# State-space copies on a second queue, with parity semaphores and 512-byte pieces

## What was changed

ScalarE issues the copies out of the preceding tiles and of own tile 0, right after its last eviction; the other copies out and all copies in stay with SyncE. Each buffer has its own semaphores, so copy out i waits for copy in i-2. `XT` and `yT` keep the four 64-element pieces of a step together (512 bytes) in place of 64 elements at a time (128 bytes). VectorE's bias sums stand ahead of the output maps `Om`. Of the conversions on GpSimd's queue, `f1` is cast after preceding tile 1, d00 to d10 follow tiles 2 to 5, and d11 and d12 come after the last cast of tile 0.

```
+    def by_step(t):
+        return t.rearrange("p j f -> p (j f)").rearrange("p (s j c) -> p s j c", s=8, j=4)
+    def copied(i):
+        return S_xt[i % 2], 16 * (i // 2 + 1)
+    def chunks_out(engine, i, XT):
+        engine.wait_ge(A_xt, 4 * i + 4)
+        if i >= 2:
+            engine.wait_ge(L_u[i % 2], 16 * (i // 2))
+        engine.dma_start(out=xt_d[i % 2].rearrange("s p j c -> p s (j c)"),
+                         in_=by_step(XT).rearrange("p s j c -> p s (j c)")).then_inc(S_xt[i % 2], 16)
-        def chunks_out(i, XT):
-            sync.wait_ge(A_xt, 4 * i + 4)
-            if i:
-                sync.wait_ge(L_u, 16 * i)
-            sync.dma_start(out=xt_d[i % 2].rearrange("s p j c -> p j s c"),
-                           in_=XT.rearrange("p j (s c) -> p j s c", c=64)).then_inc(S_xt, 16)
...
-            sync.dma_start(out=yT(tt).rearrange("p j (s c) -> p j s c", c=64),
-                           in_=y_d[tt % 2].rearrange("(s h) (q j) c -> (h q) j s c", h=16, j=4)).then_inc(L_yt, 16)
+            sync.dma_start(out=by_step(yT(tt)).rearrange("p s j c -> p s (j c)"),
+                           in_=y_d[tt % 2].rearrange("(s h) (q j) c -> (h q) s (j c)", h=16, j=4)).then_inc(L_yt, 16)
...
-                    if 0 <= k + LEAD < NTILES:
-                        chunks_out(k + LEAD, XT_prev[k + LEAD])
...
-            if i in (2, 4, 6):
-                convert(("d", 0, i // 2 - 1))
+            if i == 1:
+                cast(("f", 1))
+            if 2 <= i <= 5:
+                convert((("d", 0, 0), ("d", 0, 1), ("d", 0, 2), ("d", 1, 0))[i - 2])
...
-                cast(("f", 1))
...
-        convert(("d", 1, 0))
         g.wait_ge(E_x, 4 * NTILES)
-        cast(("f", 0))
-        convert(("d", 1, 1), ("d", 1, 2))
-        cast(("f", 2))
+        cast(("f", 0), ("f", 2))
...
                 cast(*[(k, fc) for fc in range(1, 6) for k in "gu"])
+                convert(("d", 1, 1), ("d", 1, 2))
...
                     xB_out(i - 1, q, XT_prev[i - 1])
+                    if q == 3:
+                        chunks_out(a, i - 1, XT_prev[i - 1])
...
+        v.wait_ge(E_bias, 2)
         v.wait_ge(L_g, 16)
+        for g in range(8):
+            v.scalar_tensor_tensor(out=biasT[:, g, :], in0=bank(("bias", g // 4))[:, (g % 4) * 128:(g % 4 + 1) * 128],
+                                   scalar=lnbT[:, g:g + 1], in1=bsb[:, g, :], op0=M, op1=A).then_inc(V_bias, 1)
+        v.wait_ge(V_bias, 8)
...
```

More of the change, by code:

```diff
@@ L266, in build_program @@
     S_o = [sem(f"S_o{b}") for b in range(4)]
-    S_xt, L_u, S_ye, L_yt, S_k, L_T = sem("S_xt"), sem("L_u"), sem("S_ye"), sem("L_yt"), sem("S_k"), sem("L_T")
+    S_ye, L_yt, S_k, L_T = sem("S_ye"), sem("L_yt"), sem("S_k"), sem("L_T")
+    S_xt = [sem(f"S_xt{i}") for i in range(2)]
+    L_u = [sem(f"L_u{i}") for i in range(2)]
     C = [sem(f"C{s}") for s in range(NSLOT)]
@@ L549, in sp_program @@
         sync.dma_start(out=dcol[0:16, :], in_=k_d[:, :]).then_inc(L_ws, 16)
-        def chunks_out(i, XT):
-            sync.wait_ge(A_xt, 4 * i + 4)
-            if i:
-                sync.wait_ge(L_u, 16 * i)
-            sync.dma_start(out=xt_d[i % 2].rearrange("s p j c -> p j s c"),
-                           in_=XT.rearrange("p j (s c) -> p j s c", c=64)).then_inc(S_xt, 16)
         def chunks_in(i, U):
-            sync.wait_ge(S_xt, 16 * (i + 1))
+            sync.wait_ge(*copied(i))
             if NU <= i < NTILES:
@@ L563, in chunks_in @@
             sync.dma_start(out=U.rearrange("p g c -> p (g c)"),
-                           in_=xt_d[i % 2].rearrange("s (h q) j c -> (s h) (q j c)", q=8)).then_inc(L_u, 16)
+                           in_=xt_d[i % 2].rearrange("s (h q) j c -> (s h) (q j c)", q=8)).then_inc(L_u[i % 2], 16)
         def chunks_back(tt):
@@ L636, in sp_program @@
                 keep("v", 0)
-        chunks_out(NTILES, XT_own(0))
         chunks_in(NTILES, U_own(0))
@@ L669, in sp_program @@
             if tt == 0:
-                chunks_out(NTILES + 1, XT_own(1))
+                chunks_out(sync, NTILES + 1, XT_own(1))
                 chunks_in(NTILES + 1, U_own(1))
@@ L677, in sp_program @@
                 if fc == 0 and 0 < tt < LAST:
-                    chunks_out(NTILES + tt + 1, XT_own(tt + 1))
+                    chunks_out(sync, NTILES + tt + 1, XT_own(tt + 1))
             for h in range(2):
@@ L862, in R @@
             free(kq)
-            pe.wait_ge(L_u, 16 * (i + 1))
+            pe.wait_ge(L_u[i % 2], 16 * (i // 2 + 1))
             for gi in range(8):
@@ L1120, in xB_out @@
             a.wait_ge(E_x, 4 * i + j + 1)
-            a.activation(out=XT[:, j, :].rearrange("p (s n c) -> p n s c", n=4, c=16),
+            a.activation(out=by_step(XT)[:, :, j, :].rearrange("p s (n c) -> p n s c", c=16),
                          in_=bank(("x", i, j)).rearrange("p (n s c) -> p n s c", s=8, c=16), func=AF.Copy).then_inc(A_xt, 1)
@@ L1131, in Y_out @@
             a.wait_ge(E_y, 4 * tt + q + 1)
-            a.wait_ge(S_xt, 16 * (NTILES + tt + 1))
+            a.wait_ge(*copied(NTILES + tt))
             a.activation(out=Ye(tt)[:, 8 * q:8 * q + 8, :], in_=bank(("Y", tt, q)).rearrange("p (g c) -> p g c", c=64),
@@ L1140, in gelu_glu @@
                 a.activation(out=XT_own(tt)[:, j, :].rearrange("p (n s c) -> p n s c", s=8, c=16),
-                             in_=yT(tt)[:, j, :].rearrange("p (s n c) -> p n s c", n=4, c=16),
+                             in_=by_step(yT(tt))[:, :, j, :].rearrange("p s (n c) -> p n s c", c=16),
                              func=AF.Gelu_apprx_tanh).then_inc(A_yg, 1)
@@ L1160, in v_gelu @@
             if tt == 0 and b == 0:
-                a.wait_ge(S_xt, 16 * NTILES)
+                a.wait_ge(*copied(NTILES - 1))
             for h in range(2):
@@ L1209, in preceding @@
                         if 1 <= i - 1 <= 4:
-                            a.wait_ge(S_xt, 16 * (i - 1))
+                            a.wait_ge(*copied(i - 2))
                         elif i - 1 == 5:
@@ L1213, in preceding @@
                         elif i - 1 > 5:
-                            a.wait_ge(S_xt, 16 * (i - 2))
+                            a.wait_ge(*copied(i - 3))
                     xB_out(i - 1, q, XT_prev[i - 1])
+                    if q == 3:
+                        chunks_out(a, i - 1, XT_prev[i - 1])
                 if i == NTILES:
@@ L1258, in act_program @@
             preceding(k)
-        a.wait_ge(S_xt, 16 * (NTILES - 1))
+        a.wait_ge(*copied(NTILES - 2))
         for j in range(4):
             xB_out(NTILES, j, XT_own(0))
+        chunks_out(a, NTILES, XT_own(0))
         for b in range(4):
@@ L1507, in dve_program @@
         v.memset(e3, 0.0).then_inc(V_tab, 1)
[L1508 to L1513, removed]
         def prev_sums(i, q):
```

## The program it belongs to

```
h = rms_norm(x); proj = h @ w_in                     # u_A | v_A | x_B | gate_A | gate_B
y_A = gelu(u) * (masked W_s @ layer_norm(gelu(v)) + b)    # 128-frame blocks
y_B = complex diagonal state space over x_B          # 32 groups of 16 channels, 64 states
y_B = gelu(y_B); y_B = y_B * sigmoid(y_B @ w_glu + b_glu)
m = sigmoid(gate_A) * (y_A @ P_A) + sigmoid(gate_B) * (y_B @ P_B)
x = x + m @ w_out
x = x + (silu(h2 @ w_gate) * (h2 @ w_up)) @ w_down   # h2 = rms_norm(x)
out = rms_norm(x)
```

## Baseline

| | |
|---|---|
| time, median of 3 (range) | 2188.96 us (2187.19 to 2190.95) |
| profiled execution, its span | 2189.26 us, 2187.3 us |
| PE, DVE, ACT, POOL busy | 1945.6, 1126.6, 670.4, 247.2 us |
| HBM read, written | 351.57 MB, 62.13 MB |
| DMA packets, of them under 512 B | 167384, 111408 |

### Its profile

How to read it: one execution, slowest core, us unless ns; L and a number is a source line. 1 busy time by engine, 2 the same in 40 slices (tenths; PEclk the granted TensorE clock), 3 DMA queues, 4 the chain that set the end, 5 groups by cost and what they waited for, 6 DMA issues and landing times.

```text
span 2187.3 us, 33866 instructions; the slowest of 8 cores (2163.7 to 2187.3 us)
## 1 busy us (share of the span) xinstructions
PE 1945.6 (89%) x10980; PEld 937.3 (43%) x10980; DVE 1126.6 (52%) x2064; ACT 670.4 (31%) x1131; POOL 247.2 (11%) x389
## 2 busy tenths in 40 slices
PE   2464647696999999999999999999999999999897
PEld 1242323342444444444444444444444444444443
DVE  7833658534437462747174717381647254725412
ACT  6453212341133413341234123411441144213210
POOL 6634000110001000100011001100110010000001
PEclk9787868798999999999999999999999999999999
DMA  7748986879964545554655365536553655454342
GB/s 217 156 105 156 146 201 147 213 174 199 253 202 179 182 143 183 198 160 148 193 212 154 131 197 197 184 111 202 212 158 132 198 193 188 135 174 174 141 132 103
DMA packets 167384, 376.57 MB, mean 172 GB/s; under 512 B 111408, under 2 KB 111792, under 8 KB 135856
## 3 DMA queue, kind: packets, MB, share of 16 engines
q1 hardware_dynamic: 162176, 340.85, 48.7%
q0 software_dynamic: 5040, 33.56, 10.1%
HBM read 351.57 MB, written 62.13 MB: 189 GB/s over the span
## 4 chain that ended last, share of the span: by engine, by line
PE 77%; DMA 8%; DVE 8%; issue 3%; SPq 1%; ACT 1%; POOL 1%; DVEq 0%; POOLq 0%; ACTq 0%
PE ps L1066 14%; PE ps L901 14%; PE ps L1049 13%; PE ps L1042 13%; PE ps L1022 5%; PE ps L1000 5%; PE ps L834 4%; DMA arena<-w_f 4%; PE ps L842 3%; PE ps L1007 2%; DVE arena L1341 2%; DMA xt_d<-arena 2%; DMA arena<-xt_d 2%; SPq L586 1%; PE ps L891 1%
## 5 line engine op out<-in xcount | busy, mean ns | idle before, releaser
L901 PE MATMUL ps<-arena 128*128 128x512 bf16 x1536 | 345.8, 384 | 6.7 <-DVE arena L1575 6.0
L1049 PE MATMUL ps<-arena 128*128 128x512 bf16 x1408 | 337.1, 383 | 15.1 <-DMA arena<-w_f 15.1
L1042 PE MATMUL ps<-arena 128*128 128x512 bf16 x1408 | 338.0, 384 | 8.3 <-DMA arena<-w_f 6.8
L1066 PE MATMUL ps<-arena 128*128 128x512 bf16 x1408 | 305.2, 379 | 0.0
L715 POOL TENSOR_TENSOR arena<-arena 128x1 f32<-128x1 f32 x160 | 52.7, 329 | 1681.8 <-ACT arena L1086 1466.7
L1315 ACT ACTIVATE arena<-ps 128x512 f32<-128x512 f32 x176 | 104.4, 597 | 430.7 <-PE ps L1042 401.0
L901 PEld LDWEIGHTS ps<-arena 128*128 128x128 bf16 x1536 | 149.9, 99 | 187.9 <-issue 19.9
L1086 ACT ACTIVATE arena<-arena 128x1024 bf16<-128x1024 f32 x160 | 168.9, 1056 | 168.2 <-DVE arena L1711 101.9
L1049 PEld LDWEIGHTS ps<-arena 128*128 128x128 bf16 x1408 | 138.6, 99 | 185.5 <-issue 22.7
L1774 DVE TENSOR_TENSOR arena<-arena,ps 128x512 bf16<-128x512 f32 x176 | 120.0, 686 | 187.2 <-PE ps L1049 185.1
L1066 PEld LDWEIGHTS ps<-arena 128*128 128x128 bf16 x1408 | 137.3, 98 | 164.5
(11 more groups left out here) (148 smaller groups left out, 2013.7 us busy)
## 6 DMA issues: line engine op xcount, KB each, us to landing
arena<-w_d SPq DMA_DIRECT2D x193, 1024.0 KB, 6.0
arena<-w_f POOLq DMA_DIRECT2D x24, 1024.0 KB, 18.0
w_d<-arena SPq DMA_DIRECT2D x23, 1024.0 KB, 12.1
arena<-w_d SPq DMA_DIRECT2D x35, 512.0 KB, 5.0
arena<-x_prev SPq DMA_DIRECT2D x32, 512.0 KB, 6.6
arena<-x_own SPq DMA_DIRECT2D x32, 512.0 KB, 6.3
out<-arena SPq DMA_DIRECT2D x32, 512.0 KB, 2.9
arena<-w_d SPq DMA_DIRECT2D x16, 768.0 KB, 6.3
```

Of the source, the lines that this page charges most:

```text
L901: t = pe.matmul(bank(key), w[:, k, i * 128:(i + 1) * 128], hTa[:, k, :], start=(k == 0), stop=(k == 7))
L1042: t = pe.matmul(bank(key), w[:, k, ff * 128:(ff + 1) * 128], hTb[:, k, :], start=(k == 0), stop=(k == 7))
L1049: t = pe.matmul(bank(key), w[:, k, ff * 128:(ff + 1) * 128], hTb[:, k, :], start=(k == 0), stop=(k == 7))
L1066: t = pe.matmul(bank(("d", tt, h, b)), act[:, f, b * 128:(b + 1) * 128], w[:, fi, :], start=(f == 0), stop=(f == NF - 1))
```

## Forecast, written ahead of the run

The prediction took TensorE's waits for data in the first 300 us as the bound, TensorE being nearly always busy from about 700 us. Gains of 20 + 40 = 60 us, less 5 us given back, gave 2134 us, range 2100 to 2168.

## Measured

The kernel now needs 2.6% less time.

The changed kernel takes 2133.12 us in the median, against 2189.09 us for the kernel before in the same comparison: a ratio of 0.9744, 95% interval 0.9725 to 0.9763, or 56 us less. The profiled execution took 2132.93 us, its slowest core 2131.0 us.

A forecast was written before the change was run, and what follows sets the result against it.

The forecast's parts named there:

- 5 us given back: In tile 0: d11 and d12, converted late, compete with tile 0's last casts and cost 5 us.
- the wait for the bias sums: First 300 us: TensorE's 27.7 us wait for a PSUM bank ends some 25 us sooner, counted as 20 us.
- the crowded copies: Between 172 and 237 us: four copies in a row, 64.3 us with DMA engines full, shrink with their tail by 40 us.
- no waiting for the copy before: In the copy chain: copy out i no longer waits for copy in i-1; part of the 40 us, not sized alone.
- no standing behind SyncE's loads: In the copy chain: copies out on ScalarE's queue aren't stuck behind SyncE's loads; part of the 40 us, not sized alone.
- fewer bytes and packets in the DMA engines' way: In the copies' stretch: 3.5 MB of conversions leave, about 24 us of engine time; copies out need a quarter of the packets.
- strongest counter-case: ScalarE, blocked on a copy in, holds back evictions; d11 and d12 late by two 20 us landings; near 2195 us; slower 0.04.

## Afterwards

### Why the prediction was right

The forecast was 2134 us, the measured median 2133.12 us. The gain was put at 60 us before the start of tile 0 with 5 us given back; it was 69 us with 12 us given back between tile 0's first gate product and its first down product. The range and both mechanisms, the wait for the bias sums and the crowded copies, hold; that the sum came out within 1 us is luck, because two terms were too small in opposite directions.

**The main cause.** The kernel is 56 us faster because the start state, from which tile 0's state space begins, comes 69 us earlier (320.8 to 251.6 us in the median core). On the start state the largest part is the place of the weight conversions: with them alone put back, it came 40 us later, some 13 us came back in tile 0, and the kernel took 2165.6 us. The copies through DRAM that turn x_B for the state space share the DMA engines with those casts, and a copy out of 0.5 MB that took 24 to 28 us in the changed kernel's chain then took 42 to 44 us. The second part is the bias sums: with them alone put back, the start state came 25 us later and the kernel took 2165.6 us as well, some 8 us of it at a lower granted clock, so in the time the two parts cost the same. Queue and order of the copies (11 us on the start state, 2145.9 us) and the size of the pieces (12 us, 2162.9 us) come after. The four delays sum to 89 us, more than the 69 us, so the parts are not independent. The conversions alone, added to the kernel before, brought 26 us on the start state and only about 10 us of time: they pay more once the other parts are in. For those other parts this was not measured, and one of them might bring more than 26 us alone: the rank given here is that of putting each part back.

**The bias sums.** The prediction took 20 us of the 27.7 us for which TensorE stood idle until VectorE freed a PSUM bank, since the same VectorE chain goes on to the maps. The step was right and sized a little low: the first output-map product comes 28 us earlier, and putting the sums back costs 25 us on the start state. It cost 33 us of time; in that kernel's profiled execution six cores also ran a stretch of tile 0 at a granted clock near 0.80, 71 us on one of them, where two cores did the same in 60 us at 1.00. That extra is read from one execution, and what set the clock there stays open.

**The copies.** The prediction put 40 us on four copies that waited for one another, by a mix of three reasons: no waiting for the copy before, no standing behind SyncE's loads, and fewer bytes and packets in the DMA engines' way. The size comes out near by subtraction (69 less the bias sums' 25 is 44 us, though the parts overlap), the weight of the reasons does not. Order and queue came first in the text, and putting them back cost 11 us; the conversions were counted as 24 us of engine time, and putting them back cost 40 us. Here the Trainium skill bears on the case: the page "DMA: Bandwidth & Descriptors", section "Issuing engines are not separate DMA queues", says that DMAs started by different engines run on the same 16 DMA engines and interleave, so that a second issuing engine saves only issue time. The runs agree: a copy out issued by ScalarE still took 42 us when casts of GpSimd's queue were in the way. The issue time itself was not small here, though, as the next paragraph shows.

One wait in the copies' way had no number in the prediction. In the kernel before, SyncE took 31.7 us to issue the eight loads of the state-space maps, the next copy in stood behind them in SyncE's order, and 28 to 32 us of this lie on the chain that ended last of every core. In the changed kernel the same issue took 7.4 us and is off the chain. With the conversions alone moved in the kernel before it stood for 13 to 16 us on the chain, some 15 us less, so more than half of those 26 us came this way and the rest through the copies themselves. With queue and order alone put back it stood on the chain again on seven cores, for 6 to 12 us, which is of the order of the 11 us by which its start state came later. This is the prediction's reason of not standing behind SyncE's loads; in the kernel before it may have been worth more than the 11 us of putting it back, which no run shows.

**The pieces.** Four times fewer packets were expected to cost the engines less. They do: 2.3 us of the 16 engines for a copy in 512-byte pieces, 4.5 us in 128-byte pieces. The Trainium skill, page "DMA: Bandwidth & Descriptors", section "Specifications", gives 512 bytes as the least transfer for line rate; this case's packets agree as far as 128 bytes cost about twice the engine time. The saving of some 2 us is small beside one copy's 24 to 28 us in the chain, but over the nine copies that ScalarE issues it is an estimated 20 us of all 16 engines (9 x 2.2 us), enough for the 12 us by which the start state came later. The time of the kernel with 128-byte pieces, 2162.9 us, overstates it: in its profiled execution two cores lost 25 us later on at a lower granted clock.

**What was given back.** The prediction allowed 5 us for d11 and d12, converted late. They cost about 12 us: they are issued right after the last cast of tile 0, and the first load of a down weight then took 20.7 us, for which TensorE waited 11.2 us (at most 0.3 us before). In the kernel before, with only the conversions moved, the same load took 20.8 us and TensorE waited 12.2 us; with d11 and d12 alone put back, the wait was gone and the time was 2144.4 us. So this term was mis-sized. The late place still brings the first down product 11.5 us forward; the 11 us of time are not clear of the spread (2132.4 to 2158.8 us with the two put back).

**What the strongest counter-case said.** It had ScalarE held in order behind a copy in, and d11 and d12 late by two landings of 20 us. ScalarE is indeed held by a copy in, but for 4.1 to 11.6 us between 90 and 300 us on seven cores, and not at all on the slowest one. On the whole it waits less: on the slowest core its waits for a copy out were 22.7 us and 13.3 us in total, against 44.3 us and 32.3 us before. d11 and d12 did what was feared, at under a third of the size.

### What to carry to other kernels

A transfer that the critical path waits for shares the DMA engines with every bulk transfer in flight, whichever engine issued it; move the bulk into stretches with free DMA time, or behind the path, and measure that before refining the path's own order (40 us on the start state here against 11 us, each put back alone). Then look at what stands right behind the new place: a bulk transfer put after the last urgent load meets the first load of the next stage. Where parts of a change act on one path, undo them one at a time as well as add one alone: here the undone parts sum to 89 us on the start state, more than the whole 69 us.

### What was not expected of the hardware

- The time that SyncE needs to issue the same transfers varies by a factor of four. The eight loads of the state-space maps took it 31.7 us in the kernel before and 7.4 us in the changed one, in SyncE's timelines:

```profile
242.63 31.70 SPq L586 DMA_DIRECT2D arena<-k_dt  x8
```
```profile
185.87 7.38 SPq L597 DMA_DIRECT2D arena<-k_dt  x8
```

  The casts of GpSimd's queue alone do not explain it. With the conversions back in the changed kernel the issue took 7.7 us, although that queue then had 58.3% of the engines; with the conversions alone moved in the kernel before, which keeps 128-byte pieces on SyncE's own queue, it took 14.8 us. Nor does any other part put back alone bring the 27.8 to 32.4 us of the kernel before: the longest on any core was 14.1 us. Which parts it takes together these runs don't show.

```profile
212.00 7.71 SPq L597 DMA_DIRECT2D arena<-k_dt  x8
```
```profile
232.72 14.76 SPq L586 DMA_DIRECT2D arena<-k_dt  x8
```

- A TensorE that is busy without a gap can stay at a lower granted clock: 71 us at 0.80 on core 1 with the bias sums put back, after 42 us at 0.68 in which it was busy 23.24 us. On core 4 of the same execution it had been busy 17.99 of 37 us at 0.77, and then ran at 1.00. What decides between the two these runs don't show.
